# Weighted sums of gathered rows, four tokens to a group of matmuls

## The edit

TensorE still waits for each token's rows in turn, but issues matmuls only at every fourth token: for each half of 512 columns, one matmul for each of the four tokens, which lie in the four column groups. A token's buffer is counted free after its second half. The matmuls, their operands and the accumulation are the same.

```diff
                         eng.wait_ge(v_in[r], before + 16 * (n // RING + 1))
-                        j, k = n % 4, i // 4
-                        for c0 in (0, 512):
-                            mm = eng.matmul(m.ps[(t - 1) % 2][32 * j:32 * j + 32, c0:c0 + 512],
-                                            wide[:, j, 32 * k:32 * k + 32], vb[:, r, c0:c0 + 512],
-                                            start=(k == 0), stop=(k == 31))
-                        mm.then_inc(v_free, 1)
+                        if i % 4 == 3:
+                            k = i // 4
+                            for c0 in (0, 512):
+                                for j in range(4):
+                                    mm = eng.matmul(m.ps[(t - 1) % 2][32 * j:32 * j + 32, c0:c0 + 512],
+                                                    wide[:, j, 32 * k:32 * k + 32],
+                                                    vb[:, (n - 3 + j) % RING, c0:c0 + 512],
+                                                    start=(k == 0), stop=(k == 31))
+                                    if c0:
+                                        mm.then_inc(v_free, 1)
```

## What the kernel has to compute

```python
def peer(h, w_q, sub_keys, u_tab, v_tab):
    ...
        u = jnp.take(u_tab, e, axis=0)
        hid = jax.nn.gelu(jnp.einsum('cd,chkd->chk', xc, u), approximate=False)
        vsel = jnp.take(v_tab, e, axis=0)
        return jnp.einsum('chk,chkd->cd', gate * hid, vsel)
```

## Where the time went without the edit

| what | value |
|---|---|
| measured time, median of 3 | 8846.02 us |
| span of the profiled execution | 8818.0 us |
| TensorE busy (L1868, the changed matmuls) | 6829.5 us (2283.2 us, x5120 records, mean 601 ns) |
| VectorE busy (L1791, products with u) | 4487.2 us (1548.0 us) |
| GpSimd busy (L1744 and L1756, issue of the gathers) | 3118.5 us (1356.2 and 1364.5 us) |
| software DMA queue (the gathers) | 1342.34 MB |

### One profiled run, no edit

One profiled execution on the slowest core, in us unless ns is written; L12 is line 12 of the kernel. 1 busy time (PEld: TensorE's weight loads), 2 busy tenths in 40 slices (PEclk: granted clock), 3 DMA queues, 4 the chain that ended last, 5 costly groups with the idle time before them and its releaser, 6 DMA issues. The chain is left out here.

```text
span 8818.0 us, 83437 instructions
## 1 busy us (share of the span) xinstructions
PE 6829.5 (77%) x31114; PEld 3864.2 (44%) x31114; DVE 4487.2 (51%) x9777; ACT 1330.0 (15%) x2593; POOL 3118.5 (35%) x2992
## 2 busy tenths in 40 slices
PE   7888888989880667667988888889898516767778
PEld 5777777745450111111257777777454301111112
DVE  4554455540179666655135544555403885666541
ACT  2222222210111000000022222222101100000000
POOL 1111111100006777777711111111000177777775
PEclk8999999999995999999989998999999769999999
DMA  2000000113238999999920000001121399999998
GB/s 74 10 10 10 11 12 14 31 57 105 69 119 285 369 381 385 381 378 407 408 75 10 10 10 11 14 12 31 35 61 41 102 329 374 388 380 380 395 409 324
DMA packets 639476, 1522.70 MB, mean 173 GB/s; under 512 B 56546, under 2 KB 285560, under 8 KB 639096
## 3 DMA queue, kind: packets, MB, share of 16 engines
q0 software_dynamic: 368640, 1342.34, 39.8%
q1 hardware_dynamic: 269680, 174.68, 6.6%
q10 hardware_dynamic: 776, 0.28, 0.0%
HBM read 1513.43 MB, written 3.67 MB: 172 GB/s over the span
## 5 line engine op out<-in xcount | busy, mean ns | idle before, releaser
L1868 PE MATMUL ps<-arena,h 128*32 128x512 f32 x5120 | 2283.2, 601 | 814.0 <-DMA arena<-peer_v,arena 811.4
L1791 DVE CUSTOM_DVE_ANT_0 arena<-arena,ya 128x1024 f32<-128x1024 f32 x1280 | 1548.0, 1226 | 1108.7 <-DMA arena<-peer_u,arena 1092.4
L448 PE MATMUL ps<-h,w 128*128 128x512 f32 x5056 | 1468.3, 451 | 290.9 <-issue 139.6
L1744 POOL DMA_INDIRECT arena<-peer_u,arena x1280 | 1356.2, 1060 | 914.5 <-issue 653.8
L1868 PEld LDWEIGHTS ps<-arena,h 128*32 128x32 f32 x5120 | 457.9, 109 | 2627.0 <-DMA arena<-peer_v,arena 1787.1
L1756 POOL DMA_INDIRECT arena<-peer_v,arena x1280 | 1364.5, 1066 | 400.4 <-issue 250.3
L448 PEld LDWEIGHTS ps<-h,w 128*128 128x128 f32 x5056 | 807.7, 198 | 961.4 <-issue 849.1
L714 POOL MEMSET arena<- 64x640 f32 (+1 forms) x80 | 44.7, 559 | 1609.8 <-POOLq L83 1606.1
L990 DVE TENSOR_TENSOR arena<-ps,level 128x512 f32<-128x512 f32 (+1 forms) x480 | 273.1, 600 | 478.9 <-PE ps L781 476.5
L1829 ACT ACTIVATE arena<-arena 128x4 f32<-128x4 f32 x320 | 66.1, 207 | 2955.8 <-DVEq L1796 2955.8
L787 PE MATMUL ps<-arena 128*128 128x128 f32 x3200 | 408.5, 285 | 51.9 <-DVE arena L990 51.9
(11 more groups left out here) (288 smaller groups left out, 8391.5 us busy)
## 6 DMA issues: line engine op xcount, KB each, us to landing
w<-w_in SPq DMA_DIRECT2D x132, 512.0 KB, 4.0
arena<-ada_w SPq DMA_DIRECT2D x24, 2048.0 KB, 10.3
arena<-peer_u,arena POOLq DMA_INDIRECT x1280, 6.3
arena<-peer_v,arena POOLq DMA_INDIRECT x1280, 6.6
w<-peer_wq SPq DMA_DIRECT2D x32, 512.0 KB, 7.6
w<-w_a_out SPq DMA_DIRECT2D x16, 512.0 KB, 3.8
w<-w_out SPq DMA_DIRECT2D x16, 512.0 KB, 3.8
w<-w_b_out SPq DMA_DIRECT2D x16, 256.0 KB, 2.8
```

The costliest lines, as they stand in the source:

```text
L448: mm = eng.matmul(psum[:, c0:c0 + n], m.w[:, slot, k, :], src[:, k, c0:c0 + n], start=(k == 0), stop=(k == KB - 1))
L1744: eng.indirect_dma_start(ub[:, n % RING, :], None, ut, off).then_inc(u_in[n % RING], 16)
L1791: eng.tensor_tensor_reduce(ub[:, r, :], ub[:, r, :], rows[:, t, :], 1.0, 0.0, ALU.mult, ALU.add, hid[:, i:i + 1]).then_inc(u_free, 1)
L1868: mm = eng.matmul(m.ps[(t - 1) % 2][32 * j:32 * j + 32, c0:c0 + 512], wide[:, j, 32 * k:32 * k + 32], vb[:, r, c0:c0 + 512], start=(k == 0 ...
```

## Forecast, written ahead of the run

The prediction took the retrieval to be bound by its gathers. Twice 13 us for late release plus 2 us a layer for the longer last group made 30 us more, 8876 us, range 8842 to 8930.

## Measured

New time over old: 1.0151, so slower.

The kernel after takes 8976.28 us (median of 4 runs, 8964.1 to 8989.85) against 8840.95 us for the kernel before on the same chip (4 runs, 8829.6 to 8857.88): a ratio of 1.0151, 95% interval 1.0132 to 1.017. It is about 135 us slower, where 30 were forecast.

What follows compares the result with a forecast made beforehand.

Steps and rivals of the forecast that it cites:

- TensorE is not the limit: Retrieval: gathers keep the DMA engines full while TensorE is busy 153.62 of 220 us; with v alone it only just keeps up.
- four tokens would take eight steps of 0.43 us, 3.4 us: TensorE's matmuls for four tokens: alternating column groups leaves one step per two records, 3.4 us instead of 5.1, off the path.
- the mixed stretch has room for the late release: Mixed gathers of u and v: eight tokens have 22 us and need 8.3, a landing of at most 8.0, and 2.7.
- a round of eight with v alone needs three issues, a landing and the release: Gathers of v alone: 3 x 1.25 + landing + 2.7, so 10.8 to 12.6 us, against 10.2 available.
- about 13 us a layer for this round: Stretch with v alone, 128 tokens in 164 us: chosen loss from late release, out of 8 to 38 us a layer.
- a shorter queue lands sooner: Gathers of v alone: reason for taking 13 us a layer; landings considered were 4.3 us (shortest seen) and 6.1.
- the clock, but for the mixed stretch: Mixed stretch: it would suffer too if TensorE's clock falls in the longer pauses; no size or chance of its own.

## Afterwards

### Why the prediction was wrong

**What the change cost, and where.** The change makes the sums of v for four tokens together, so it frees four buffers together, and late. A ring of 8 buffers then keeps GpSimd from issuing gathers where nothing but gathers of v is left: the last 128 of each layer run at 306 GB/s instead of 409 and take 56.6 and 60.0 us longer in the profiles, 116.6 us together, where the measured loss is about 135 us. That this wait is the cause is shown by the ring alone: with 12 buffers and everything else as changed, the two stretches took 170.5 and 169.0 us (170.0 and 171.5 before) and the kernel 8861.51 us instead of 8976.28, so that 21.5 of the 135 us were left.

**That TensorE is not the limit: right.** Its busy time in these matmuls fell from 2283.2 to 1135.3 us and nothing came of it. With 12 buffers for v, and a later loop's program put back to a fast place (the last step below), the kernel took 8844.41 us against 8844.4. What counts with v alone is not TensorE's work but how late a burst frees its buffers.

**That four tokens would take eight steps of 0.43 us, 3.4 us: wrong in both parts.** The four column groups run side by side: with the clock held up the burst of 16 records took 1.93 us, and four tokens had taken 4 x 1.28 = 5.1 at the pace of their gathers. But in the changed kernel it took 3.64, because the clock did not stay up. That 3.4 lies so near is luck: two errors that cancel. In the mixed stretch TensorE is busy 72.91 of 220 us and the granted clock is 0.59, a mixture of its two levels, 1.2 and 2.4 GHz; before, it was busy 153.62 us at 1.00. With v alone it pauses 2.2 to 4.6 us between bursts, at 0.57. The Trainium skill's page "TensorE: Matmul & The Clock Gate", section "HAM oscillation — how this bites in real kernels", describes a kernel in which every group of matmuls is shorter than the wait for its data and so starts at the lower level. The trace agrees: at the full clock a burst of 16 records takes 1.93 us, beside pauses of 2.2 to 4.6, and here it took 3.64.

**That the mixed stretch has room for the late release: right.** A round of eight tokens has 22 us there. With the bursts in the mixed tiles only, at a clock of 0.61, the kernel took 8848.81 us against 8839.99, and the 9 us lie in the stretches with v alone.

**That a round of eight with v alone needs three issues, a landing and the release: right, and it is the cause.** The terms were 3.75, from 4.3 us on, and 2.7. The trace has 3.73 + 5.66 + 3.87 = 13.26 us in one round and 3.75 + 6.0 + 4.0 = 13.8 on average, against the 10.24 that the queue needs.

**The step that failed: about 13 us a layer for this round, "since a shorter queue lands sooner".** The forecast had worked out 8 to 38 us a layer, for landings of 4.3 to 6.1 us, and then chosen near the lower end; with its own other terms 13 us takes a landing of about 4.6. The landing does get shorter, but from 7.7 to 5.8 us only (median), 6.0 on average for the last of four. And the next gather came 3.87 us after that landing (4.0 on average) instead of 2.7: it waits for the whole burst, and the burst ran at the lower clock. Two runs part these. With the old matmuls at a clock of 1.00 and only the counting changed to fours, the release took 2.4 us, within the forecast, but the landing 6.3: the kernel took 8908.07 us and the two stretches were 71.3 us longer. So about 71 of the 116.6 us are the release by fours, which the forecast had at 26 because its landing was too short. With the bursts held at a clock of 0.97 the stretches were 77.1 us longer, so the fallen clock adds about 40. The forecast did name the clock, but for the mixed stretch, where it costs nothing that these runs resolve.

**What the forecast did not have: some 21 us far from the change.** The second layer's loop over head pairs takes about 201 instead of 198 us a round. Its code is unchanged; it lies behind 315 more instructions of TensorE's program, since the four waits of a group no longer ride on a matmul each. The kernel before with 315 waits that are already met put in has the same slow loop, 24.2 us more between the retrievals, and 8881.33 us in all against 8844.4; the changed kernel with 12 buffers and 196 waits more has the fast one. By the measured times these two causes make up the whole loss: of 135 us the four more buffers left 21.5, and the moved program left none (8844.41 us, 8844.4 before). The Trainium skill's page "Runtime: NRT & Kernel Launch", section "Instruction fetch mechanics", says that a taken branch to a place outside the pages at hand waits until its page is fetched. The trace agrees: TensorE's branch back to the loop's start lasts 3.3 to 4.0 us when it is taken and 0.08 us when it isn't, and where the first matmul waits 12.0 to 12.8 us, a second transfer of 16 KB of instructions starts before it, where it waits 9.1 to 9.8 only one. That the loop's first instructions lie across the border of two transfers in the slow places would fit this; no run here shows it.

**What stays open.** The second mixed stretch was longest, 1402 to 1406 us against 1374 to 1395, in the three kernels whose loop was slow, the one without bursts among them. One profile each, beside runs that spread by some 28 us, doesn't tell whether that too comes from the place of the program. Nor is it shown why the landing stays near 6 us when at most eight gathers are under way and GpSimd stops after every four.

### What to carry to other kernels

Work that is put together in groups frees its buffers in groups: before doing it, add up for each stretch the issue of one group, a landing and the time to the first release, and compare it with what the ring holds at the queue's pace; here four more buffers took off all of the wait. Take the landing from a stretch with as much in the queue, not from its shortest value. An engine that has time to spare gains nothing from less work, and can lose its clock by it. When a total doesn't add up, look at stretches that the change doesn't touch: some 300 more instructions ahead of a loop moved the total by 21 us.

### What the runs showed of the hardware

- Matmuls of 32 columns in four column groups run side by side when they alternate: 16 records of 128x512 float32 in 1.93 us, where the same group's records follow each other 0.43 us apart.
- The order of work decided the clock: the same 16 records for four tokens gave 1.00 when they came token by token, and 0.57 to 0.61 when they came in bursts (0.83 with v alone and 12 buffers, 20 bursts in 100 us instead of 15).
- A gather of 0.5 MB landed in 4.1 us at the least seen here, in 5.8 to 6.1 us (median) with v alone when GpSimd stops after every four, and in 7.7 us with the queue full.
- A loop's round cost about 3 us more, its first matmul waiting 12.1 instead of 9.7 us, by where the loop stood in TensorE's program; the branch back alone lasted 3.3 to 4.0 us.
